# Gated recurrence stage: products of two levels back to back, queries packed beside the keys

**Trace summary.** The page is one execution under the profiler, slowest core; times in us unless marked ns, Lnnn a source line. Parts: engine busy times, 40 slices in busy tenths (PEclk is TensorE's granted clock), DMA queues, the critical chain, the costliest instruction groups (busy, mean ns, idle before and its releaser), DMA issues.

```text
span 2729.1 us, 43825 instructions
## 1 busy us (share of the span) xinstructions
PE 2525.1 (93%) x16914; PEld 1846.2 (68%) x16914; DVE 1200.9 (44%) x2626; ACT 597.7 (22%) x1277; POOL 729.2 (27%) x780
## 2 busy tenths in 40 slices
PE   6999999999898699999879999999999957999994
PEld 4888856665554477878668887666655536878783
DVE  1555455448774512121134554545677752121222
ACT  2343221222221111111023332122222211111111
POOL 0000044546221033433300001444452202433332
PEclk8999999999898699999989999999999968999997
DMA  8533322214342887888643333221244364878874
GB/s 303 179 117 124 120 74 74 87 67 171 127 144 97 315 304 269 302 275 274 204 168 128 116 111 108 87 83 66 77 150 164 141 223 154 303 273 282 297 251 156
DMA packets 224962, 475.28 MB, mean 174 GB/s; under 512 B 27726, under 2 KB 82094, under 8 KB 222382
## 3 DMA queue, kind: packets, MB, share of 16 engines
q1 hardware_dynamic: 204206, 416.63, 42.7%
q0 software_dynamic: 14336, 37.76, 5.6%
q10 hardware_dynamic: 6272, 18.87, 1.9%
HBM read 392.07 MB, written 81.15 MB: 173 GB/s over the span
## 4 chain that ended last, share of the span: by engine, by line
PE 89%; DMA 4%; DVE 2%; issue 2%; ACT 1%; SPq 1%; POOL 0%; POOLq 0%; ACTq 0%; DVEq 0%
PE bank L901 18%; PE bank L870 17%; PE bank L911 9%; PE bank L994 8%; PE bank L877 7%; PE bank L863 5%; PE bank L822 5%; PE bank L1095 4%; PE bank L851 3%; PE bank L856 2%; PE bank L917 2%; DMA work<-in_w_ada_dram 1%; PE bank L830 1%; PE bank L1283 1%; ACT work L1364 1%
## 5 line engine op out<-in xcount | busy, mean ns | idle before, releaser
L901 PEld LDWEIGHTS bank<-work 128*128 128x128 f32 x4096 | 511.9, 192 | 16.5 <-issue 16.5
L901 PE MATMUL bank<-work 128*128 128x144 f32 x4096 | 513.2, 288 | 2.0 <-DVE work L1710 2.0
L1364 ACT ACTIVATE work<-bank 128x256 f32<-128x256 f32 (+6 forms) x604 | 230.2, 408 | 1140.7 <-PE bank L901 331.7
L870 PE MATMUL bank<-work 128*128 128x512 f32 (+1 forms) x1152 | 465.6, 555 | 13.5 <-ACT work L1364 6.5
L1710 DVE TENSOR_TENSOR work<-work 128x256 f32<-128x256 f32 (+10 forms) x588 | 335.8, 594 | 247.0 <-PE bank L1095 213.8
L870 PEld LDWEIGHTS bank<-work 128*128 128x128 f32 x1152 | 214.1, 192 | 220.5 <-issue 204.8
L1710 DVE TENSOR_TENSOR work<-bank,work 128x144 f32<-128x144 f32 (+2 forms) x200 | 82.3, 419 | 509.9 <-ACT work L1364 502.9
L2461 POOL DMA_INDIRECT x_d<-work x128 | 168.0, 1312 | 436.7 <-DVE work L1950 407.5
L1364 ACT ACTIVATE work<-work 128x256 f32<-128x256 f32 (+4 forms) x264 | 175.5, 666 | 497.4 <-DVE work L1710 247.1
L822 PE MATMUL bank<-cst,work 128*128 128x128 f32 (+2 forms) x1196 | 156.8, 271 | 89.9 <-DVE work L1756 29.3
L911 PE MATMUL bank<-work 128*128 128x512 f32 x512 | 236.6, 605 | 0.0
(11 more groups left out here) (186 smaller groups left out, 2634.5 us busy)
## 6 DMA issues: line engine op xcount, KB each, us to landing
work<-in_w_gate_dram SPq DMA_DIRECT2D x32, 2048.0 KB, 9.0
work<-in_w_up_dram SPq DMA_DIRECT2D x32, 2048.0 KB, 13.9
work<-in_w_down_dram SPq DMA_DIRECT2D x32, 2048.0 KB, 11.8
work<-in_w_ada_dram SPq DMA_DIRECT2D x32, 1024.0 KB, 5.5
work<-sum_d SPq DMA_DIRECT2D x18, 1024.0 KB, 5.1
work<-in_w_ada_dram SPq DMA_DIRECT2D x8, 2048.0 KB, 12.4
work<-in_w_in_dram SPq DMA_DIRECT2D x8, 2048.0 KB, 15.4
hT_d<-work SPq DMA_DIRECT2D x18, 512.0 KB, 4.5
```

The lines of the kernel that those rows point to most:

```text
L870: mm = pe.matmul(bank[:, bk, 0:w.shape[-1]], h[:, ch, :], w[:, ch, :], start=(ch == 0), stop=(ch == DC - 1))
L901: mm = pe.matmul(bank[:, 4 + f, o:o + CAP_S + CAP_P], w[:, ch, f * P:(f + 1) * P], e_xt[:, ch, :], start=(ch == 0), stop=(ch == DC - 1))
L1364: return act.activation(out, in_, func, **kw)
```

**Starting point.**

| | before |
|---|---|
| median of 3 runs | 2727.34 us |
| profiled execution, its own time | 2730.9 us |
| span of its profile | 2729.1 us |
| TensorE busy (share of the span) | 2525.1 us (93%) |
| VectorE busy | 1200.9 us (44%) |
| ScalarE busy | 597.7 us (22%) |
| mean granted TensorE clock | 0.953 |
| `grams` (L1095), share of the chain that ended last | 4% |

**Reference program.**

```python
def chunked_linear_recurrence(q, k, v, log_g, s0):
    ...
        b = jnp.cumsum(gb, axis=2)
        diff = jnp.where(causal, b[:, :, :, None, :] - b[:, :, None, :, :], 0.0)
        dec = jnp.where(causal, jnp.exp(diff), 0.0)
        ...
            A = jnp.einsum("bhtk,bhsk,bhtsk->bhts", qb, kb, dec)
        o = jnp.einsum("bhts,bhsv->bhtv", A, vb) + jnp.einsum("bhtk,bhkv->bhtv", qb * jnp.exp(b), S)
        ...
        S = jnp.exp(b_end[:, :, 0, :, None]) * S + jnp.einsum("bhsk,bhsv->bhkv", kb * jnp.exp(b_end - b), vb)
```

**Patch.** Keys and queries of a level are both packed by ScalarE, into `h_kc[i % 2]` and `h_qc[i % 2]`, so there are two pairs of buffers, and the products read both as plain slices. VectorE's multiplication waits for the two packings and no longer for the products. The masked copies (`place`) run after every second level, two at a time. On TensorE the products of levels 1 and 2, 3 and 4, 5 and 6 stand one behind the other; level 7 stays alone. The blocks between them are moved accordingly.

```diff
-        h_kc = take(2 * P)
+        h_kc = [take(2 * P), None]
...
+        h_kc[1] = take(2 * P)
+        h_qc = [take(2 * P) for _ in range(2)]
...
                     elif i == 1:
-                        pe.wait_ge(sem["h_qk"], by("h_qk", n))
-                        pe.wait_ge(sem["h_kc"], by("h_kc", n, 1))
+                        pe.wait_ge(sem["h_kc"], by("h_kc", n, 2))
                         pe.wait_ge(sem["h_lc"], before("h_lc", n))
                     else:
-                        pe.wait_ge(sem["h_kc"], by("h_kc", n, i))
-                        pe.wait_ge(sem["h_x"], by("h_x", n, 2 * i - 2))
+                        pe.wait_ge(sem["h_kc"], by("h_kc", n, 2 * i))
                         pe.wait_ge(sem["h_lc"], by("h_lc", n, i - 1))
...
-                        k, q = (h_kk[rows(j), c], h_q[par][rows(j), c]) if i == 0 else (h_kc[rows(j), c], crossed(h_Q, half, rows(j), c))
+                        k, q = (h_kk[rows(j), c], h_q[par][rows(j), c]) if i == 0 else (h_kc[i % 2][rows(j), c], h_qc[i % 2][rows(j), c])
...
                     query_channels(h, 0)
-                    grams(t, n, 1)
                     query_channels(h, 1)
                     value_rows(h, 0, 4)
+                    grams(t, n, 1)
                     grams(t, n, 2)
...
-                    grams(t, n, 3)
                     pe.wait_ge(sem["p_eB"], by("p_eB", n))
                     forget_channels(h, 0)
                     condition_rows(0, m)
+                    grams(t, n, 3)
                     grams(t, n, 4)
...
                     forget_channels(h, 1)
+                    forget_channels(h, 2)
                     grams(t, n, 5)
-                    forget_channels(h, 2)
                     grams(t, n, 6)
                     forget_channels(h, 3).then_inc(sem["p_mm"], 1)
                     grams(t, n, 7)
...
-                for i in range(1, 5):
-                    grams(t, n, i)
-                    mm = channels_of(z_h[0], i, i + 1)
+                channels_of(z_h[0], 1, 3)
+                grams(t, n, 1)
+                grams(t, n, 2)
+                channels_of(z_h[0], 3, 5)
+                grams(t, n, 3)
+                grams(t, n, 4)
                 channels_of(z_h[0], 5, 6).then_inc(sem["u_mm"], 1)
-                grams(t, n, 5)
...
                 channels_of(z_h[1], 4, 5, 2)
+                grams(t, n, 5)
                 grams(t, n, 6)
...
-                        act.wait_ge(sem["h_lv"], by("h_lv", n, i))
-                    v = h_kc.rearrange("p (n two i) -> p n two i", two=2, i=half)
-                    ev(v, crossed(h_K[t % 2], half)).then_inc(sem["h_kc"], 1)
+                        act.wait_ge(sem["h_lv"], by("h_lv", n, i - 1))
+                    for dst, src, first in ((h_kc[i % 2], h_K[t % 2], 0), (h_qc[i % 2], h_Q, 1)):
+                        if first:
+                            act.wait_ge(sem["h_qk"], by("h_qk", n))
+                            if i > 1:
+                                act.wait_ge(sem["h_x"], by("h_x", n, 2 * i - 2))
+                        ev(dst.rearrange("p (n two i) -> p n two i", two=2, i=half), crossed(src, half)).then_inc(sem["h_kc"], 1)
...
+                def place(i):
+
                     dve.wait_ge(sem["h_lv"], by("h_lv", n, i + 1))
-                    if i == 1:
-                        dve.wait_ge(sem["h_kc"], by("h_kc", n, 1))
-                        dve.wait_ge(sem["h_dup"], by("h_dup", n))
-                    else:
-                        dve.wait_ge(sem["h_tt"], by("h_tt", n, i - 1))
-                    for pair, first in ((h_K[t % 2], 1), (h_Q, 0)):
-                        v = crossed(pair, half)
-                        tt(v, v, opposite(tot[i - 1], first, half)).then_inc(sem["h_x"], 1)
                     dve.wait_ge(sem["h_lc"], by("h_lc", n, i))
...
                     dve.copy_predicated(dst, mask, src).then_inc(sem["h_lc"], 1)
+
+                for i in range(1, NL + 1):
+                    half = 1 << (i - 1)
+                    if i == 1:
+                        dve.wait_ge(sem["h_dup"], by("h_dup", n))
+                    else:
+                        dve.wait_ge(sem["h_tt"], by("h_tt", n, i - 1))
+                    for part, (pair, first) in enumerate(((h_K[t % 2], 1), (h_Q, 0))):
+                        dve.wait_ge(sem["h_kc"], by("h_kc", n, 2 * i - 1 + part))
+                        v = crossed(pair, half)
+                        tt(v, v, opposite(tot[i - 1], first, half)).then_inc(sem["h_x"], 1)
                     v = tot[i - 1].rearrange("p a (b two) -> p a b two", two=2)
                     tt(tot[i], v[:, :, :, 0], v[:, :, :, 1]).then_inc(sem["h_tt"], 1)
+                    if i % 2 == 0:
+                        place(i - 1)
+                        place(i)
+                    elif i == NL:
+                        place(i)
```

More of the change, by code:

```diff
@@ L411, in trunk @@
             "p_mm": 3, "p_eA": 1, "p_q": 1, "p_eB": 1, "p_f": 3, "p_sg": 1, "p_eG": 1, "p_gst": 16,
-            "u_two": 1, "h_dup": 1, "u_ev2": 1, "h_qk": 2, "h_tt": 8, "h_x": 14, "h_kc": 7, "h_kb": 2,
+            "u_two": 1, "h_dup": 1, "u_ev2": 1, "h_qk": 2, "h_tt": 8, "h_x": 14, "h_kc": 14, "h_kb": 2,
             "h_lv": 8, "h_lc": 8, "h_dS": 2, "h_oe": 2, "h_qe": 1, "h_st": 48,
@@ L1802, in tile_h @@
                 last.then_inc(sem["h_lc"], 1)
-                for i in range(1, NL + 1):
-                    half = 1 << (i - 1)
+                def place(i):
                     dve.wait_ge(sem["h_lv"], by("h_lv", n, i + 1))
-                    if i == 1:
-                        dve.wait_ge(sem["h_kc"], by("h_kc", n, 1))
-                        dve.wait_ge(sem["h_dup"], by("h_dup", n))
-                    else:
-                        dve.wait_ge(sem["h_tt"], by("h_tt", n, i - 1))
-                    for pair, first in ((h_K[t % 2], 1), (h_Q, 0)):
-                        v = crossed(pair, half)
-                        tt(v, v, opposite(tot[i - 1], first, half)).then_inc(sem["h_x"], 1)
                     dve.wait_ge(sem["h_lc"], by("h_lc", n, i))
```

**Estimate beforehand.** TensorE's queue was taken to bound the gated stage. Packed queries (0.21 + 0.03 us) and three pairs (3 x 0.29 = 0.87 us) give 1.1 us a tile, times 18 tiles 20 us: 2707 us expected, range 2701 to 2717.

**Outcome.** Change in run time: -0.95%.

The changed kernel takes 2703.18 us (median of 4 runs, 2700.3 to 2704.96), against 2727.27 us for the kernel before in the same series: a ratio of 0.9905, with a 95% interval of 0.9893 to 0.9917, or 24.1 us less. The forecast was 2707 us, 20 us less, with a range of 2701 to 2717.

What follows compares the result with a forecast made beforehand.

Steps and rivals of the forecast that it cites:

- only TensorE's queue counts: Gated stage: TensorE sets the pace, busy without a gap, so only shortening its queue helps while other engines stay in time.
- packed queries bring level 1 to the others' time: Level 1's eight instructions, 0.92 us against 0.71 or 0.72 later: about 0.21 us a tile saved, 0.03 more for level 2.
- a visit costs time in the 128-partition work around it: Projection block joined to its neighbour: second sixteen matmuls add 1.79 us instead of 1.98, saving 0.19 us for each pair.
- a visit costs another 0.10 us in the products themselves: Eight 64-partition instructions take 0.61 us right behind others of their kind, 0.71 as a level alone: 0.10 us saved.
- ScalarE and VectorE stay in time: Off the path: ScalarE's 7 more packings a tile take some 3 us of idle time; VectorE's work is the same.
- The feared end: Masked copies and query packing make two pairs' second level wait 1 us each a tile: 36 us, about 2743; slower 0.03.
- The tightest place: Level 4, whose keys were packed 1.6 us before their products started; the second packing leaves about 1 us.

**Why the prediction was right, and where its sum was short.**

The main cause: TensorE's queue set the time of the gated stage, and the new order has three visits less in every tile; a visit is one stay of 64-partition products (a level's eight instructions, or a pair's sixteen) between 128-partition work, and each one that was taken out or put in was worth 0.39 us. With only TensorE's old order put back, and all the packing, buffers and waits of the change kept, the stage took 528.8 us in the two layers, against 507.6 with the change and 533.1 before it. The order is thus 21.2 of the stage's 25.5 us, five sixths of the gain; the packed queries are the other 4.3. The program as a whole went from 2727.27 to 2703.18 us, 24.1 us less.

- That only TensorE's queue counts: right. In a whole tile TensorE is busy for 30.71 of 30.71 us before and for 29.28 of 29.28 after, with the same 269 instructions at a granted clock of 1.00, and the span fell by 26.3 us where TensorE's busy time fell by 26.6.
- That packed queries bring level 1 to the others' time (forecast 0.21 us a tile, and 0.03 for level 2): right. With the old order and packed queries level 1 takes 0.64 us from start to start instead of 0.85, and level 2 takes 0.65 instead of 0.68. With the new order and the queries copied, but left in the strided layout, the first pair takes 1.34 us instead of 1.09 and the stage 4.4 us more. So it is the layout that TensorE reads, and not level 1's place in the queue. The Trainium skill, "Advanced Engine Details and Errata", section SBUF Cachelines, says that at least two hits on a line of 16 bytes are needed to absorb the memory's access latency; by that, single elements should lose and pairs should not (at level 1 the view `crossed` takes successive elements alternately from two places some 256 elements apart, at level 2 pairs of them). The traces agree for the single elements of level 1 (0.21 us over 8 instructions); the pairs of level 2 still lose 0.03.
- That a visit costs time in the 128-partition work around it (forecast 0.19 us a visit): right, and it holds where no projection block is split or joined. With four transposes put between the products of levels 3 and 4 the transposes took 0.59 us instead of 0.49 and the block behind them 3.77 instead of 3.67, which is 0.10 on each side of the new visit.
- That a visit costs another 0.10 us in the products themselves: this is the term that was too small. It is 0.19: two levels take 1.28 us apart (0.64 each) and 1.09 in a pair. The forecast set the duration of eight instructions that stand behind others, 0.61 us, against that of a level alone, 0.71. Both durations run to the end of the last instruction, so what the following work loses by starting late is in neither of them. The way that was used for the projection blocks, with the first part taken off the whole, gives it from the trace of before: in the stage that follows, twelve 64-partition instructions in a row take from 383.44 to 383.76 + 0.61 = 384.37 us, which is 0.93, and the first four take 0.49; the other eight add 0.44. A level alone takes 0.64 or 0.65 us from start to start, so this way would have given 0.20. The changed kernel shows 1.16 - 0.71 = 0.45 for the second eight. With 0.19 in place of 0.10 the sum is 3 x 0.38 + 0.24 = 1.38 us a tile, or 24.8 us in 18 tiles, instead of 20; measured are 1.43 a tile and 25.5 in the stage.
- That ScalarE and VectorE stay in time: right. From 70 to 326 us, the gated stage of the first layer but for its first 7 us, TensorE waits for nothing in the changed kernel; ahead of that it waits 1.08 us for VectorE, as the kernel before does too. ScalarE's added work was put at some 3 us a tile and is 2.05, since two packings in a row take 0.72 to 0.78 us where one took 0.42 to 0.45. The feared end, with the second level of two pairs waiting 1 us each, did not come. The tightest place was to be level 4, with about 1 us to spare. The timelines of ScalarE (its two packings for level 4) and of TensorE (the pair of levels 3 and 4) in one tile of the changed kernel:

```profile
163.60 0.75 ACT L1367 ACTIVATE work<-work 128x256 f32<-128x256 f32 x2
...
164.80 1.16 PE L1095 MATMUL bank<-work 64*128 64x128 f32 x16
```

The packings end at 164.35 us; the products of level 4 are the second half of the pair, so they begin about 165.35 (the middle of the pair's 1.10 us from start to start, an estimate), and some 1 us was left.

Where a visit's 0.39 us go shows in the starts of single instructions. These rows of TensorE's timeline are from the products of level 5 in the kernel before, each from a narrow window of its own, so that it begins with the instruction that is meant (start, duration, engine, line, operation, tiles, count):

```profile
173.41 0.28 PE L863 MATMUL bank<-work 128*128 128x128 f32 x1
173.61 0.38 PE L1095 MATMUL bank<-work 64*128 64x128 f32 x2
173.82 0.39 PE L1095 MATMUL bank<-work 64*128 64x128 f32 x4
174.05 0.28 PE L1095 MATMUL bank<-work 64*128 64x128 f32 x2
174.26 0.38 PE L863 MATMUL bank<-work 128*128 128x128 f32 x1
174.47 0.50 PE L863 MATMUL bank<-work 128*128 128x128 f32 x3
```

Inside the 128-partition block instructions start 0.11 us apart; the 64-partition ones start in twos, and the twos 0.11 us apart. Four steps take 0.20 to 0.21 us instead: from the last 128-partition instruction to the first two of the level (173.41 to 173.61), from these to the next two (173.61 to 173.82), from the last two to the 128-partition work (174.05 to 174.26), and from its first instruction to its second (174.26 to 174.47). Each is about 0.10 us too long, which together makes the 0.39 but for rounding. The forecast had the first and the last of them in its 0.19 and the second in its 0.10; the third, the way out, was in neither. In a pair none of the four lies between the two levels, whose second eight instructions add 0.45 us, four times 0.11.

The Trainium skill, "TensorEngine Tiling (Array Packing)", section Key Properties, says that a change of the tiling mode drains TensorE. The traces agree in that the cost goes with the change from 64 to 128 partitions and back: 0.39 us a visit, and nothing of the kind between two levels of one pair, though a semaphore wait stands between them. Whether a drain is what happens inside was not measured.

Left open: the whole times of the runs with the queries copied in the strided layout (2706.25 us) and with one pair parted by four transposes (2708.12 us) lie too near to the changed kernel's 2703.18 us to rank them by themselves; those two verdicts rest on the lengths of the stage and the tile, which repeat from layer to layer within 0.6 us. Of the difference in span 0.8 us lie outside the gated stage, less than the runs of one kernel differ by (2700.3 to 2704.96 us), and no run went after it.

**What to carry to other kernels.**

Where TensorE is busy without a gap, count its changes between 64-partition and 128-partition products: here each visit cost 0.39 us, beside projections and beside transposes alike, and a second pair of buffers that lets two visits become one paid although it cost another engine copies in its idle time. Price such a term by differences of whole groups (two together less one alone, or start to start), never by a duration that ends with the group's own last instruction. Look at how TensorE reads the operand that streams through it (here the queries): a copy on an idle engine that makes it contiguous was worth 0.21 us for a level's eight instructions where single elements were read, and next to nothing where the runs were longer.

**What the runs showed of the hardware that was not expected.**

A visit of eight 64-partition instructions costs the same 0.39 us whether it splits a projection block of 32 instructions or stands beside four short transposes, and half of it (0.20) falls on the work around it, where a profile by line doesn't show it as the products' cost. It comes as four steps that are each 0.10 us too long, two on the way in and two on the way out. The strided read costs only in the finest steps: 0.21 us at single elements, 0.03 at pairs, and nothing that the trace shows from runs of four on (the pair of levels 3 and 4 takes 1.09 us with either layout).
